# Recurrence's preparation among the input products of a hybrid decoder step

## What was changed

The preparation of the recurrence moves from `block_rwkv` into `block_front`. TensorE's part of it stands behind the chunks 0, 2, 4, 6, 8, 11, 13 and 15, ScalarE's behind the evacuations of the chunks 1, 3, 5, 7, 10, 12, 14 and 18, VectorE's replaces its evacuations. ScalarE evacuates all 24 chunks. The chunks use two pairs of PSUM banks instead of three; the preparation has banks 4 to 6, and adaptation products from the fifth on have bank 7 alone. The recurrence's columns stay first (`A6` before the others), the convolution's come second, and VectorE computes the convolution at the end of its list in `block_front`. Products of the preparation take 512 + 8 columns (prompt and samples) instead of 260 + 260. The input ring has 3 buffers. The normalised input lies in `mixT` and `zD`, the small loads and the low-rank weights in tensors that are filled later. SyncE issues the small loads behind the third adaptation load, the states' load behind the fourth input load, the states' store before the last two input loads. `block_rwkv` begins with the transposes; two of their copies out of PSUM are VectorE's, two ScalarE's, and SyncE waits for row copies by ScalarE.

```diff
 PIECES = [
-    (0, 256, ["A0", "A1"]), (256, 256, ["A2", "A3"]), (512, 256, ["A4", "A5"]), (768, 128, ["A6"]),
+    (768, 128, ["A6"]), (0, 256, ["A0", "A1"]), (256, 256, ["A2", "A3"]), (512, 256, ["A4", "A5"]),
+    (D0, 256, ["Z0", "Z1"]), (D0 + 256, 256, ["Z2", "Z3"]), (D0 + 512, 256, ["Z4", "Z5"]),
     (B0, 256, ["N0", "N1"]), (B0 + 256, 256, ["V0", "V1"]), (B0 + 512, 140, ["V2", "GL"]),
     (C0, 256, ["D0", "D1"]), (C0 + 256, 256, ["V3", "QI"]), (C0 + 512, 36, ["KI"]),
-    (D0, 256, ["Z0", "Z1"]), (D0 + 256, 256, ["Z2", "Z3"]), (D0 + 512, 256, ["Z4", "Z5"]),
 ]
-RING_IN = 4
+RING_IN = 3
...
+    def parts(c, x):
+        return [(ps[:, 4 + c, :], x[:, P_]), (ps[:, 6, 8 * c:8 * c + DEC], x[:, SEQ:NTOK])]
...
+                if n == 10:
+                    sp.wait_ge(row_ok, 1)
...
             for j, (n, i, name) in enumerate(chunks):
-                if j % 2 == 0:
-                    continue
                 act.wait_ge(z_mm, j + 1)
-                b = 2 * (j % 3)
+                b = 2 * (j % 2)
...
                 for dst, p0, rows, scale in evac_parts(name):
...
+                prep(j)
...
+            def prep(j):
+                if j == 0:
+                    pe.wait_ge(p_in, 16 * (len(PRM) + 5))
...
+                elif j == 2:
+                    pe.wait_ge(prep_v, 1)
+                    pe.wait_ge(prep_a, 1)
+                    through_lora(0, 32).then_inc(prep_mm, 1)
+                elif j == 4:
+                    pe.wait_ge(prep_a, 2)
+                    through_lora(32, 64).then_inc(prep_mm, 1)
+                elif j == 6:
+                    pe.wait_ge(m_ok, 1)
+                    pe.wait_ge(prep_a, 3)
+                    pe.wait_ge(prep_v, 3)
+                    head_sums(yT).then_inc(prep_mm, 1)
+                elif j == 8:
+                    pe.wait_ge(prep_a, 4)
+                    pe.wait_ge(prep_v, 4)
+                    head_sums(yT).then_inc(prep_mm, 1)
...
+                elif j == 15:
+                    pe.wait_ge(prep_a, 7)
+                    pe.wait_ge(prep_v, 10)
...
-                if j >= 3:
-                    pe.wait_ge(z_ev[(j - 3) % 2], (j - 3) // 2 + 1)
+                if j >= 2:
+                    pe.wait_ge(z_ev, j - 1)
...
                 if j in after:
                     ada(after[j])
+                prep(j)
...
@@ block_rwkv, scalar @@
+            act.wait_ge(mm, MM0 + 2)
+            rows_out(3, bR)
+            act.wait_ge(mm, MM0 + 4)
+            nc.scalar.activation(urow, ps[0:DEC + 2, 2, 0:GW], ACT.Copy).then_inc(row_ok, 1)
+            act.wait_ge(mm, MM0 + 6)
+            rows_out(1, vR)
...
@@ block_rwkv, tensor @@
+            to_rows(3, nbW)
+            to_rows(2, kapW)
...
+            pe.wait_ge(row_ok, 2)
+            to_rows(0, kk)
+            pe.wait_ge(row_ok, 3)
+            to_rows(1, v_)
+            pe.wait_ge(ev, 4)
...
@@ block_rwkv, vector, end @@
-            for c in range(2):
-                w0, w1, w2 = (par("conv_w", 2 * j + c) for j in range(3))
...
-            L(TT(u, cum, zD[:, 0:2, :], ALU.mult))
-            v.wait_ge(act_ok, 6)
+            v.wait_ge(act_ok, ACT0 + 1)
             L(TT(yT, yT, scr, ALU.mult))
```

More of the change, by code:

```diff
@@ L163, in build, with column, halves @@
             block_combine(nc, io, G, c, sem, sbt)
+PRM = [("rwkv_mu", 7), ("rwkv_w0", 2), ("rwkv_a0", 2), ("rwkv_kk", 2), ("rwkv_ka", 2), ("rwkv_rk", 2),
+       ("rwkv_gn_g", 2), ("rwkv_gn_b", 2), ("conv_w", 6)]
+FIRST_OF = dict(zip((name for name, _ in PRM), itertools.accumulate([0] + [n for _, n in PRM])))
+NPRM = sum(n for _, n in PRM)
+CH = 64
+NCH = SEQ // CH
+def column(small, name, i):
+    return small[:, FIRST_OF[name] + i:FIRST_OF[name] + i + 1]
+def halves(ap):
+    return ap.rearrange("p (a n) -> p a n", a=2)
@@ new lines, in block_front @@
+    prm = small[:, 0:NPRM]
+    shT = small[:, 32:32 + 56].rearrange("p (c s) -> p c s", s=DEC)
+    par = lambda name, i: column(small, name, i)
+    vec = G["vec"]
+    wW, tmp, gg, kk, k2, bk, cum, kapW, nbW = (vec[:, i] for i in range(9))
+    r_, k_, v_ = zA[:, 0:2], zA[:, 2:4], zA[:, 4:6]
+    yT, bonus, beta = mixT[:, 0:2], mixT[:, 2:4], mixT[:, 4:6]
+    Sst = mixT[:, 2:6].rearrange("p c n -> p (c n)")
+    S0 = Sst[:, 0:1024].rearrange("p (a b) -> p a b", a=16)
+    S1 = Sst[:, 1024:2048].rearrange("p (a b) -> p a b", a=16)
@@ new lines, in _ @@
+            L(STT(k2, k2, 1.0, k_, ALU.add, ALU.mult))
+            v.wait_ge(prep_mm, 4)
+            L(TT(yT, r_, k2, ALU.mult))
+            for i in range(2):
+                L(TS(yT[:, i], yT[:, i], par("rwkv_rk", i), None, ALU.mult))
+            v.sem_inc(prep_v, 1)
+            evac_ada(7)
+            v.wait_ge(prep_a, 4)
+            L(TS(cum, cum, 1e-12, None, ALU.max))
+            L(v.reciprocal(cum, cum))
+            L(TT(kk, kk, cum, ALU.mult))
+            L(TT(bk, kk, tmp, ALU.mult))
@@ L908, in _ @@
-            L(v.tensor_copy(W[:, :, P_], cum[:, :, P_]))
-            v.sem_inc(vec_ok, 1)
-            step()
-            for i in range(2):
-                L(TT(halves(nbW[:, i]), pair(4 + 2 * i), halves(v_[:, i]), ALU.mult))
-            v.sem_inc(ev, 1)
-            v.wait_ge(act_ok, 3)
-            for x, src in enumerate((W, kk, bk, k2, r, v_)):
-                L(v.tensor_copy(xexp[:, x], src[:, :, SEQ:NTOK].unsqueeze(3).broadcast_to((128, 2, DEC, 4))))
-            v.sem_inc(lo_ok, 1)
```

687 lines of the change are left out of this document (354 added, 333 removed).

## What the kernel has to compute

```python
mod = silu(c) @ w_ada + b_ada
h = layernorm(x) * (1 + sc1) + sh1
z = h @ w_in                      # za 896 | zb 652 | zc 548 | zd 768 columns
# RWKV, preparation
zs = za + mu * (z_prev - za)      # z_prev: the token before
r, k, v, w_lo, a_lo, g_lo = split(zs)
decay = exp(-0.606531 * sigmoid(w0 + tanh(w_lo) @ w2))
a = sigmoid(a0 + a_lo @ a2);  g = sigmoid(g_lo) @ g2
kk = k * kk_w;  kk = kk / max(sqrt(sum(kk * kk)), 1e-12)
k = k * (1 + (a - 1) * ka)
# RWKV, recurrence over the tokens
s = s * w_t - (s @ kk_t) (kk_t * a_t) + v_t k_t;  y_t = s @ r_t
out = (groupnorm(y) + sum(r * k * rk) * v) * g
# short convolution
u = c_gate * xin;  y_d = b_gate * (conv_w[0] u[t-2] + conv_w[1] u[t-1] + conv_w[2] u[t])
```

## Baseline

| | us |
|---|---|
| median of 3 runs (2139.82 to 2140.5) | 2140.08 |
| the profiled execution, its own time | 2135.92 |
| its span, first to last instruction | 2133.6 |
| TensorE matmul busy | 1622.6 |
| VectorE busy | 936.7 |
| ScalarE busy | 224.8 |
| GpSimd busy | 266.1 |
| mean granted TensorE clock | 0.854 |

### One profiled run, no edit

How to read it: one execution, slowest core, us unless ns; L and a number is a source line. 1 busy time by engine, 2 the same in 40 slices (tenths; PEclk the granted TensorE clock), 3 DMA queues, 4 the chain that set the end, 5 groups by cost and what they waited for, 6 DMA issues and landing times. The chain is left out here.

```text
span 2133.6 us, 51812 instructions
## 1 busy us (share of the span) xinstructions
PE 1622.6 (76%) x20898; PEld 1116.4 (52%) x20899; DVE 936.7 (44%) x2347; ACT 224.8 (11%) x582; POOL 266.1 (12%) x515
## 2 busy tenths in 40 slices
PE   4999617848786764945998759879889898988665
PEld 3878517838554332433665436546556565665321
DVE  3000385554588674674443314324334343433128
ACT  1000111103444100000000000000000000000000
POOL 0000200004201400000111101111111111111021
PEclk9999758967658867967999979979989999999766
DMA  9741100032410141635999999999995689989983
GB/s 302 267 141 43 53 11 1 1 120 102 197 81 1 41 198 63 258 153 226 405 410 412 415 413 396 399 414 411 413 412 220 271 330 411 414 334 395 413 308 140
DMA packets 132048, 533.17 MB, mean 250 GB/s; under 512 B 19611, under 2 KB 36048, under 8 KB 97474
## 3 DMA queue, kind: packets, MB, share of 16 engines
q1 hardware_dynamic: 110426, 474.66, 56.3%
q0 software_dynamic: 19952, 56.76, 7.1%
q10 hardware_dynamic: 1600, 0.79, 0.2%
HBM read 509.20 MB, written 24.95 MB: 250 GB/s over the span
## 5 line engine op out<-in xcount | busy, mean ns | idle before, releaser
L2757 PE MATMUL ps<-wgu,xTm 128*32 128x256 f32 x10112 | 607.1, 398 | 100.4 <-DMA wgu<-in_moe_wgu 88.0
L2757 PEld LDWEIGHTS ps<-wgu,xTm 128*32 128x32 f32 x10112 | 400.4, 115 | 295.5 <-issue 160.7
L2825 DVE STREAM_TRANSPOSE gs<-ps 128x256 f32<-128x256 f32 x158 | 71.0, 450 | 450.6 <-PE ps L2757 450.6
L2770 PE MATMUL ps<-wd,aT 128*32 128x256 f32 x2528 | 162.9, 400 | 76.1 <-issue 44.3
L348 PE MATMUL ps<-hT,w_ring 128*128 128x260 f32 (+2 forms) x768 | 172.8, 386 | 2.0 <-DVE hT L390 2.0
L2770 PEld LDWEIGHTS ps<-wd,aT 128*32 128x32 f32 x2528 | 92.5, 113 | 144.3 <-issue 118.2
L348 PEld LDWEIGHTS ps<-hT,w_ring 128*128 128x128 f32 (+2 forms) x768 | 140.6, 184 | 32.3 <-issue 4.8
L2851 DVE COPY orow<-ps 128x256 f32 x79 | 33.6, 425 | 192.6 <-PE ps L2770 192.6
L2718 POOL COPY gidx<-rowtok 128x1 int32 (+1 forms) x79 | 14.3, 181 | 827.9 <-DVE xTm L2818 827.9
L2802 ACT ACTIVATE ones<-hx 128x128 f32<-128x128 f32 x79 | 24.5, 310 | 746.6 <-DVE hx L2829 746.6
L2714 POOL DMA_INDIRECT xg<-h_dram,gidx x79 | 79.6, 1007 | 64.6 <-POOL gidx L2718 63.0
(11 more groups left out here) (657 smaller groups left out, 1869.4 us busy)
## 6 DMA issues: line engine op xcount, KB each, us to landing
wgu<-in_moe_wgu SPq DMA_DIRECT2D x128, 2048.0 KB, 25.1
wd<-in_moe_wd SPq DMA_DIRECT2D x32, 2048.0 KB, 34.4
room<-in_moe_wd SPq DMA_DIRECT2D x16, 2048.0 KB, 31.7
mixT<-in_moe_wd SPq DMA_DIRECT2D x16, 2048.0 KB
ada_ring<-in_w_ada SPq DMA_DIRECT2D x12, 2048.0 KB, 12.1
w_ring<-in_w_in SPq DMA_DIRECT2D x10, 1024.0 KB, 5.4
outbuf<-orow POOLq DMA_DIRECT2D x79, 128.0 KB, 8.4
outbuf<-zD SPq DMA_DIRECT2D x8, 512.0 KB
```

What stands on the lines that cost most here:

```text
L2757: m = pe.matmul(ps[32 * c:32 * c + 32, p, 0:256].rearrange("r (s j f) -> r s j f", s=2, j=4), xT[:, k, :], blocks[:, :, p, :, c, :], start ...
L2770: m = pe.matmul(ps[32 * c:32 * c + 32, 6, 0:256], aT[:, k, :], wd[b][k // 4][:, k % 4, 256 * c:256 * c + 256], start=(k == 0), stop=(k == ...
L2825: v.transpose(gs[:, p], ps[:, p, 0:256]).then_inc(gu_ev, 1)
```

## A guess before measuring

TensorE alone was taken to bound the front, with a serial preparation chain behind it. Terms -96.65 + 12.7 + 9.5 - 5.4 - 1.4 = -81.3 took 2135.92 to 2054.6; plus 4.2 for the median, 2058.8, range 2051 to 2071.

## Timing with the edit

The changed kernel takes 2054.99 us in the median of four runs (2052.42 to 2059.47), the kernel before 2139.95 us beside it (four runs). The medians lie 85 us apart. The forecast was 2058.8. The profiled execution took 2054.52 us with a span of 2052.8, against 2135.92 and 2133.6, so 81.4 us less; the sum of the prediction was -81.3.

The account below looks back on a forecast made before the run.

Parts of the forecast that it names:

- Term 1: Stretch behind the front: the recurrence's preparation leaves the path and runs beside the chunks, -96.65 us.
- the covers priced at nothing: Front: VectorE's moved work and ScalarE's 24 evacuations cost nothing as long as every hand-over meets its chunk.
- The tightest one: Hand-over behind chunk 1: ScalarE's evacuation, tanh and sigmoid take 4.7 us; TensorE wants the result after 9.1.
- The long chain on VectorE: Front, behind chunk 7: root, reciprocal, products, scans, some 15 us, wanted by ScalarE behind chunk 10, 27 us after chunk 7.
- Term 2: Front: TensorE's added products, transposes, replications and operand changes cost +12.7 us (9 to 17).
- Term 3: Start of the recurrence block: barrier, 41 transposes and row copies leave +9.5 us (8 to 13).
- Term 4: Recurrence tail: the convolution leaves VectorE's path behind the reciprocal, -5.4 us.
- Term 5: First pair of tiles: TensorE enters warm, -1.4 us (bounds 0 and 1.5).
- The rendezvous: Rival, front: one to three missed hand-overs give back 4 to 20 us, 2063 to 2079, likely 2070; chance 0.20.
- The slower clock: Rival, chunk loop: insertions drop TensorE's clock, 7.0 us more per chunk, up to 2227 us; chance 0.06.
- the larger gain: Rival: insertions overlap with chunk matmuls and later blocks run a little warmer, 2051 us; chance 0.08.

Follow-up runs that it names:

- the two-reciprocal kernel: Changed kernel with two extra reciprocals (13.3 us, results unused) on VectorE in the front, behind the reciprocal of the norm of kk; 2055.30 us.
- the kernel with three: Changed kernel with three extra reciprocals (20.0 us, results unused) on VectorE in the front, behind the reciprocal of the norm of kk; 2068.05 us.
- the kernel that undoes it: Changed kernel with the convolution put back in the tail, behind the second reciprocal of the recurrence block; 2061.69 us.
- the four extra products: Changed kernel with four more head-sum products on TensorE behind chunk 6, their results overwritten; 2066.23 us.

## Looking back

### Why the prediction was right

**Term 1 (-96.65) and the covers priced at nothing** held. In the front TensorE has no gap between its matmuls, so no rendezvous was missed. The tightest one, walked as 4.7 of 9.1 us, reads so in ScalarE's timeline of the changed kernel:

```profile
65.17 1.28 ACT L438 ACT_TABLE_LOAD   x1
66.46 0.64 ACT L438 ACTIVATE zA<-zA 32x520 f32<-32x520 f32 x1
67.10 1.28 ACT L439 ACT_TABLE_LOAD   x1
68.40 0.63 ACT L439 ACTIVATE zA<-zA 64x520 f32<-64x520 f32 x1
```

The result is there at 69.03 and TensorE takes it at 73.47. Each activation follows its table load by 0.01 to 0.02 us, so the drain that the Trainium skill (ScalarE: Activation LUTs, What ACT_TABLE_LOAD costs) adds to a switch is not seen here either. The long chain on VectorE has 13.3 us of slack or more, which the two-reciprocal kernel shows. The walk took ScalarE's exponentials for the end of that chain. In the kernel with three ScalarE does stand there for 9.24 us, but what TensorE waits for is the adaptation sum, a hand-over that the walk left out.

**Term 2 (+12.7)** measured +13.55. The five slots add up to 3 x 2.25 + 2 x 2.08 = 10.9 (9.6 in the sum, and part of the 0.9 for operands), the small ones to 1.74 (2.2). The remaining 0.9 is in the chunks. Five more of them end in an insertion (0, 2, 4, 6, 8). Behind the first pair, a pair of chunks with one stop took 14.22 us before; with two it takes 14.42 (7.21 each, as 64.37 - 57.16) where the new stop is the parameter transposes or a low-rank product, and 14.31 where it is the head sums. So a new stop costs 0.2 or 0.1 us in the chunks, 0.8 for the five, on top of what its slot takes; behind chunks where an adaptation product already stood the pair is still 14.22. The sum had 0.9 for eight stops at 0.1, which is 0.8 by its own numbers.

**Term 3 (+9.5)** measured +6.65, the term that was most off, though still a small one. I priced 41 transposes at the 0.171 us of the kernel before. That row lies in a stretch with a mean granted clock of 0.58. Entered at 1.00 (second row of the first fence), sixteen take 1.91 us, and 41 take 249.26 to 253.90, 4.6 us instead of 7.0. The kernel with all copies on VectorE leaves 0.76 us for the sharing, which I had counted in.

**Term 4 (-5.4)** measured -5.48 (18.83 to 13.35) and is shown by the kernel that undoes it.

**Term 5 (-1.4)** did not come: from the first tile to the reciprocal it is 130.6 us against 130.4 before. The first pair did start its big products 9.11 us behind its first matmul, the warm figure of the earlier trace rows to the digit. But the block gave it back. TensorE's rows of the changed kernel, first and second pair:

```profile
264.12 20.25 PE L948 MATMUL ps<-par_buf 128*128 128x128 f32 x152 [2.56 <-DVE par_buf L1099]
...
304.56 0.71 PE L954 MATMUL ps<-vec 64*128 64x128 f32 x8
```

From the first tile to the second pair it is 49.55 us against 50.08 before (382.79 less 332.71), so 0.5 of the 1.46 us is left; where the other 0.9 went inside the pair is not shown. In the seven profiles whose TensorE enters the tiles like this the pair takes 48.6 to 50.7 us, so 1.5 us is less than the spread. From the second pair to the reciprocal it is 81.07 against 80.33. Most of the difference there (0.5 of 0.7 us) is in the chain over the eight chunks of tokens, VectorE's rows of the kernel before and then of the changed one:

```profile
437.04 0.29 DVE L1045 TENSOR_TENSOR ST<-ps,NS 128x128 f32<-128x128 f32 x1 [0.61 <-PE ps L819]
437.88 0.29 DVE L1045 TENSOR_TENSOR ST<-ps,NS 128x128 f32<-128x128 f32 x1 [0.55 <-PE ps L819]
```

```profile
359.02 0.29 DVE L1135 TENSOR_TENSOR ST<-ps,NS 128x128 f32<-128x128 f32 x1 [0.74 <-PE ps L1032]
360.11 0.29 DVE L1135 TENSOR_TENSOR ST<-ps,NS 128x128 f32<-128x128 f32 x1 [0.80 <-PE ps L1032]
```

A step takes 0.84 us with VectorE waiting 0.55 for TensorE, or 1.09 with 0.80. The kernel before had two short steps in this execution and one in its repetition, the changed kernel none and two in its repetition. So this part looks like spread between executions rather than the change, and a gain of 1.5 us from a warm start is no larger than it.

The sum of terms 1 to 3 was -74.45 and measured -76.5; 4 and 5 were -6.8 and measured -5.2; the unchanged stages, which I had held to be unchanged in length, differ by -2.6 (compression), +1.6 and +3.4 (attention) and -0.3 (the rest), +2.1 in sum, and the start of the program, -1.2, makes up the rest. The misses had both signs and cancelled. That the span came out within 0.5 us of the sum (-80.8 against -81.3) is therefore luck in part; a term alone was off by up to 2.9 us.

The forecast of the median is further off, 2058.8 against 2054.99. I had carried over the 4.2 us by which the median of the kernel before lay above its profiled execution; in the changed kernel that difference is 0.5 us. The bounds in the sum are also added up wrongly: the four unfavourable ends (17, 13, -5.4, 0) give -72 and the favourable ones (9, 8, -5.4, -1.5) -86.6, not -74 and -86. The stated range holds both.

**The rivals.** The rendezvous was not missed; the kernel with three extra reciprocals shows what it would have cost. The slower clock did not come: small matmuls at eight places left the front at 0.99. The oscillation that the Trainium skill tells of (TensorE: Matmul & The Clock Gate, A second HAM failure mode: psum-queue depth-cycling) comes with short idle times between groups of matmuls, and this trace has none in the front; after the one idle time that an experiment made, 6.62 us, the next adaptation product ran at a granted clock of 0.50 (3.64 us) and the replications behind it took 0.94 instead of 0.87 us, so nearly at full speed again. The 2051 of the larger gain is just below the runs (2052.42 the lowest).

### What to carry to other kernels

A preparation that alternates between engines is worth hiding under a matmul loop as long as each hand-over's slack is walked in the order of the lists; here 13 us more on the covering side were free and 20 cost 8. Price what moves into a busy loop at the loop's clock, and not at that of the row where it stood. Check a change that is worth a few microseconds by its stage, since an unchanged stage moved by 3 us between two executions of one kernel, and by 5 us between kernels whose edits did not touch it.

### What I had not expected of the hardware

- Float32 transposes of 128 x 128 take 0.12 us each with TensorE entering at a granted clock of 1.00 (sixteen in 1.91 us), 0.171 and 0.246 in the colder stretches of the kernel before.
- Two float32 products of 32 rows and 512 columns on different rows of the array take 1.13 us from first start to last end. The slot with two of them behind each other is 2.25 us long, the one with the pair 1.39: 0.86 less, which is the whole price of one product in the sum of term 2. So the second costs nothing that shows.
- VectorE's reciprocal of 1040 columns takes 6.65 us, two of 520 take 3.40 each: splitting costs 0.15 us in them and lets the root start 3.3 us sooner.
- The compression took 74.6 to 79.0 us over eleven profiled executions with the same work. The mean granted clock was 0.84 in all that took 74.6 to 75.5, and 0.76 to 0.80 in four of the five that took 77.7 to 79.0; the fifth (78.2, with the four extra products) had 0.83, so the clock goes with the length but does not settle it.
